# Selection, masked attention, dilated attention and output projection of two batches in one barrier-free program

### What is the reference?

```python
# A) sparse attention, 8 heads of 64: 4 indexer heads score every causal key
rel   = einsum('bqhd,bsd->bqhs', q_idx, k_idx)
score = einsum('bqhs,bqh->bqs', relu(rel), w_idx) * idx_scale
top_val, top_idx = top_k(where(causal, score, -inf), 256)
a = softmax(q . k[top_idx] * scale + bias) @ v[top_idx]
# B) dilated attention, 8 heads, (window, dilation) = (128,1), (512,4), (2048,16)
b = sum(num_p) / sum(den_p)          # three banded patterns, merged
# output
x + concat(a * silu(za), b * silu(zb)) @ w_out
```

### What does the change do?

The projection program is unchanged. The six programs after it become one, with no barrier inside. Both batches' A, B and F are streams of one call of `run`. K and V of A are no longer resident: for each query tile they are loaded again, two key blocks at a time, into four buffers. The large tiles are dealt to the four slots in fixed lists instead of one shared queue. A count may go one of three ways (ScalarE, VectorE with its accumulator, VectorE with TensorE fold), picked by modelled load. B works on one head pair at a time, two query blocks at once, and moves values and results in slices of 130 columns instead of 520. Two multiplications of F move to GpSimd, and all stores of A, B and F to the sync queue.

```diff
-        for b in range(NB):
-            with contextlib.ExitStack() as st:
-                KaT = sb("KaT_s", [128, 4, S], BF16)
-                VA = sb("VA_s", [128, NT, 520], BF16)
-                NQ = 3
+            NQ, NKV, NVB = 2, 4, 4
+            Kr = [sb(f"Kr{j}", [128, 4, 256], BF16) for j in range(NKV)]
+            Vr = [sb(f"Vr{j}", [128, 2, 520], BF16) for j in range(NKV)]
-                queue = {True: list(range(NT - 1, NSMALL - 1, -1)), False: list(range(2, NSMALL)) + [1, 0]}
+            queue = [[(b, i) for b in range(NB) for i in range(NT - 1 - j, NSMALL - 1, -4)] for j in range(4)]
+            queue.append([(b, i) for b in range(NB) for i in list(range(2, NSMALL)) + [1, 0]])
...
+            def costs(way, n):
+                if way == "act":
+                    return {"act": 0.5 + 0.000833 * n}
+                if way == "dve":
+                    return {"dve": 0.27 + 0.00105 * n}
+                return {"dve": 0.65 + 0.00052 * n, "pe": 0.00045 * n}
+            def pick(n):
+                load = {k_: P.busy[k_] - base[k_] + due[k_] for k_ in due}
+                top = max(load.values())
+                price = {k_: math.exp((load[k_] - top) / SPREAD) for k_ in due}
+                way = min(("act", "dve", "fold"), key=lambda y: sum(price[k_] * c_ for k_, c_ in costs(y, n).items()))
...
+            def kv_ld():
+                for j in range(NJ):
+                    yield lambda: j < len(order)
+                    b, i = order[j]
+                    for c in range(0, i + 1, 2):
+                        yield lambda: state["kvl"] < state["kvu"] + NKV
+                        kr, vr = Kr[state["kvl"] % NKV], Vr[state["kvl"] % NKV]
+                        w = min(2, i + 1 - c)
+                        yield DM("sp", _dma(kr[:, :, 0:128 * w], ka_v[b][:, :, c * 128:(c + w) * 128]), [dKa], [kr])
+                        yield DM("sp", _dma(vr[:, 0:w, :], Va_d[b, c * 128:(c + w) * 128, :].rearrange("(t p) f -> p t f", p=128)), [dVa], [vr])
+                        state["kvl"] += 1
...
-                P.run([select(s, s < 4) for s in (4, 0, 1, 2, 3)] + [att_ld(), att_qk(), att_ex(), att_pv()])
-                P.barrier()
-                P.flush()
...
+            def b_work(w):
+                pbf, rs_ = pbB[w], resB[w]
+                while bq["next"] < NB * 4 * NU:
...
+                    yield lambda: bq["hp"] >= k and state["bl"] > n and not all(pheld)
+                    pk = take(pheld, lg)
...
+                    yield AC(1.02, _act(pbf[:], pl[:], ACTF.Exp, scale=0.125), [pl], [pbf], (), 0.1)
...
+                    yield DM("sp", _dma(dst, rs_[:]), [rs_], [], [bresd[b]])
...
+            def f_work(w):
+                for b in range(NB):
+                    if w == 0:
+                        yield lambda: bq["out"][b] == 4 * NU
...
+                        yield lambda: len(fready[b]) > n
+                        t = fready[b][n]
...
+            P.run([ki_ld()] + [select(s, s < 4) for s in (4, 0, 1, 2, 3)] + [att_ld(), kv_ld(), att_qk(), att_ex(), att_pv(),
+                                                                            b_ld(), bv_ld(), b_work(0), b_work(1), f_work(0), f_work(1)])
+            P.flush(final_tokens=P.dma_last)
```

More of the change, by code:

```diff
@@ new lines, in build, with take, count @@
+        with contextlib.ExitStack() as st:
+            sb = mk(st)
+            kiT2 = sb("kiT2", [128, S], BF16)
+            NSEL = 5
+            NSMALL = 11
+            WIDE = [S - 128 * j for j in range(4)] + [128 * NSMALL]
+            NQ, NKV, NVB = 2, 4, 4
+            scb = [sb(f"sc{j}", [128, WIDE[j]], F32) for j in range(NSEL)]
+            nmb = [sb(f"nm{j}", [128, S], FP8) for j in range(5)] + [sb(f"nms{j}", [128, 128 * NSMALL], FP8) for j in range(2)]
+            rbuf = [sb(f"rbuf{j}", [128, 1024], F32) for j in range(2)]
+            pbuf = [sb(f"pbuf{j}", [128, 1024], BF16) for j in range(2)]
+            Kr = [sb(f"Kr{j}", [128, 4, 256], BF16) for j in range(NKV)]
+            Vr = [sb(f"Vr{j}", [128, 2, 520], BF16) for j in range(NKV)]
+            Qi = [sb(f"Qi{j}", [128, 8, 128], BF16) for j in range(NQ)]
+            qii = [sb(f"qii{j}", [128, 4, 128], BF16) for j in range(NSEL)]
+            Gi = [sb(f"Gi{j}", [128, 8, 64], BF16) for j in range(NQ)]
+            pvs = [sb(f"pvs{j}", [128, 2, 4, 65], F32) for j in range(2)]
+            rden = [sb(f"rden{j}", [128, 2, 4, 1], F32) for j in range(2)]
+            t1 = sb("t1", [128, 2, 4, 64], F32)
+            mixed = [sb(f"mixed{j}", [128, 2, 4, 64], BF16) for j in range(2)]
+            cntb = [sb(f"cnt{j}", [128, 1], F32) for j in range(NSEL)]
+            negmb = [sb(f"negm{j}", [128, 1], I32) for j in range(NSEL)]
+            candb = [sb(f"cand{j}", [128, 1], I32) for j in range(NSEL)]
+            stepb = [sb(f"step{j}", [128, 1], I32) for j in range(NSEL)]
+            preb = [sb(f"pre{j}", [128, 1], I32) for j in range(NSEL)]
+            sgnb = [sb(f"sgn{j}", [128, 1], F32) for j in range(NSEL)]
+            upb = [sb(f"up{j}", [128, 30], F32) for j in range(NSEL)]
+            backb = [sb(f"back{j}", [128, 30], I32) for j in range(NSEL)]
+            QWo = sb("QWo", [128, 8192], BF16)
+            Qb = QWo[:].rearrange("p (h s) -> p h s", h=2)
+            Wo = QWo[:].rearrange("p (c n) -> p c n", c=8)
+            Kbt = sb("Kb", [128, S], BF16)
+            Kb = Kbt[:]
+            KbT = [T(Kbt[:, j * 2048:(j + 1) * 2048]) for j in range(2)]
+            xf = KbT
+            xv = [Kbt[:, j * 2048:(j + 1) * 2048].bitcast(F32) for j in range(2)]
+            EBh = sb("EBh", [128, 3, 512], BF16)
+            Vb2 = [sb(f"Vb{j}", [128, 2, 130], BF16) for j in range(NVB)]
+            pbB = [sb(f"pbB{j}", [128, 1024], BF16) for j in range(2)]
+            resB = [sb(f"resB{j}", [128, 2, 130], F32) for j in range(2)]
+            mix = [sb(f"mix{j}", [128, 1024], BF16) for j in range(2)]
+            rr = [[sb(f"rr{j}_{q}", [128, 8, 65], F32) for q in range(3)] for j in range(2)]
+            gb = [sb(f"gb{j}", [128, 8, 64], BF16) for j in range(2)]
+            rdf = [sb(f"rdf{j}", [128, 8, 1], F32) for j in range(2)]
+            mixT = pbB
+            lg = [T(pair[0]), T(pair[1])]
+            pv_ps = T(pair[2])
+            bank = [T(pair[3][:, j * 512:(j + 1) * 512]) for j in range(2)]
+            for z_ in qii + Qi:
+                P.op("pool", lambda e, z_=z_: e.memset(z_[:], 0.0), writes=[z_], cost=0.9)
+            NJ = NB * NT
+            state = {"done": 0, "ld": 0, "ki": 0, "ex": 0, "pv": 0, "kvl": 0, "kvu": 0, "bl": 0}
+            queue = [[(b, i) for b in range(NB) for i in range(NT - 1 - j, NSMALL - 1, -4)] for j in range(4)]
+            queue.append([(b, i) for b in range(NB) for i in list(range(2, NSMALL)) + [1, 0]])
+            held = [False, False]
+            pheld = [False, False]
+            ring = []
+            scoring = []
+            scored = [0] * NB
+            due = {"act": 0.0, "dve": 0.0, "pe": 0.0}
+            base = {k_: P.busy[k_] for k_ in due}
+            SPREAD = 150.0
+            free_nm = {True: list(range(5)), False: [5, 6]}
+            nm_of = {}
+            order = []
+            mixd = [[T(None) for i in range(NT)] for b in range(NB)]
+            bresd = [T(None) for b in range(NB)]
+            fready = [[] for b in range(NB)]
+            qa_v = [QaT_d[b].rearrange("(c hh p) s -> hh p c s", hh=2, p=64) for b in range(NB)]
+            qi_v = [qiT_d[b].rearrange("(c hh p) s -> hh p c s", hh=2, p=64) for b in range(NB)]
+            ka_v = [KaT_d[b].rearrange("(c p) s -> p c s", p=128) for b in range(NB)]
+            pairs = [(i + 2) // 2 for i in range(NT)]
+            def take(hold, tiles):
+                k = min((x for x in range(2) if not hold[x]), key=lambda x: P.when("pe", [], [tiles[x]], []))
+                hold[k] = True
+                return k
+            def count(way, s, n, nm_, s1, rd):
+                sc, cnt = scb[s], cntb[s]
+                if way == "act":
@@ L672, in count_act @@
                     yield AC(0.5 + 0.000833 * n, _act(nm_[:, :n], sc[:, :n], ACTF.Sign, bias=s1, scale=-1.0, accum=cnt[:, 0:1]),
                              [sc] + rd, [nm_, cnt], (), 0.4)
[L674 to L680, removed]
@@ L765, in att_qk @@
-                def att_qk():
-                    for j in range(NT):
-                        yield lambda: state["ld"] > j
-                        i = order[j]
-                        nm_ = nmb[nm_of[i]]
-                        Q_ = Qi[j % NQ]
-                        for c in range(i + 1):
+                    settle(way, n)
+                    return
+                if way == "dve":
+                    yield DV(0.27 + 0.00105 * n, _ts(nm_[:, :n], sc[:, :n], s1, None, ALU.is_ge, ALU.add, accum=cnt[:, 0:1]),
+                             [sc] + rd, [nm_, cnt], (), 0.4)
+                    settle(way, n)
+                    return
@@ new lines, in count @@
```

(197 more changed lines are left out.)

434 lines of the change are left out of this document (88 added, 346 removed).

### Where does the old version spend its time?

How to read it: one execution, slowest core, us unless ns; L and a number is a source line. 1 busy time by engine, 2 the same in 40 slices (tenths; PEclk the granted TensorE clock), 3 DMA queues, 4 the chain that set the end, 5 groups by cost and what they waited for, 6 DMA issues and landing times. The chain is left out here.

```text
span 7022.2 us, 133230 instructions; the slowest of 8 cores (6933.0 to 7022.2 us)
## 1 busy us (share of the span) xinstructions
PE 5222.2 (74%) x40236; PEld 3250.6 (46%) x40236; DVE 4077.9 (58%) x5542; ACT 4295.0 (61%) x5635; POOL 3423.9 (49%) x6698
## 2 busy tenths in 40 slices
PE   6989988855677777777757765667777777774866
PEld 2333334413455555555536531445555555553742
DVE  4332233357777676777516456777767767751745
ACT  4655566656777676676538415777766667653831
POOL 3222122248766666676531105876665767652110
PEclk8888799968899999999979586899999999997868
DMA  7322222230100000000014494010000000002458
GB/s 217 121 90 73 71 79 83 71 125 5 40 16 29 18 26 16 26 25 21 17 48 158 145 289 152 6 39 16 27 20 23 23 25 24 22 12 79 150 179 275
DMA packets 253182, 505.61 MB, mean 72 GB/s; under 512 B 82304, under 2 KB 147744, under 8 KB 244288
## 3 DMA queue, kind: packets, MB, share of 16 engines
q1 hardware_dynamic: 195584, 323.51, 15.9%
q0 software_dynamic: 56896, 173.58, 6.7%
HBM read 321.34 MB, written 175.62 MB: 71 GB/s over the span
## 5 line engine op out<-in xcount | busy, mean ns | idle before, releaser
L298 DVE TENSOR_SCALAR nm_u<-sc_u,cand_u 128x2944 fp8e5<-128x2944 f32 (+17 forms) x930 | 1563.8, 1686 | 410.4 <-POOL cand_u L302 382.3
L298 POOL TENSOR_SCALAR step_u<-cnt_u,up_u 128x1 int32<-128x1 f32 x1800 | 1293.9, 721 | 1006.3 <-DVE cnt_u L252 645.0
L248 PE MATMUL pair<-nm_u,ident_u 128*128 128x256 fp8e5 (+1 forms) x10126 | 1345.9, 287 | 517.1 <-DVE nm_u L298 460.6
L248 PEld LDWEIGHTS pair<-nm_u,ident_u 128*128 128x128 bf16 x10126 | 1005.7, 103 | 797.7 <-issue 626.2
L287 ACT ACTIVATE pbuf_u<-pair 128x1024 bf16<-128x1024 f32 x1056 | 1051.6, 1018 | 482.7 <-PE pair L248 472.9
L287 ACT ACTIVATE nm_u<-sc_u,cand_u 128x2048 fp8e5<-128x2048 f32 (+17 forms) x372 | 1007.0, 2707 | 451.7 <-POOL cand_u L302 245.0
L248 PE MATMUL pair<-ident_u,nm_u 128*128 128x512 bf16 x1848 | 731.7, 396 | 247.4 <-ACT pbuf_u L287 230.0
L248 PE MATMUL pair<-Qi_u,KaT_s_u 128*128 128x256 bf16 x4224 | 844.2, 283 | 0.2
L306 DVE SCALAR_TENSOR_TENSOR sc_u<-rbuf_u,wi_all_u,sc_u 128x1024 f32<-128x1024 f32 (+7 forms) x640 | 707.7, 1106 | 197.0 <-ACT rbuf_u L287 173.2
L302 POOL TENSOR_TENSOR pre_u<-cand_u,back_u 128x1 int32<-128x1 int32 x1800 | 739.7, 415 | 124.6 <-POOL cand_u L302 3.7
L252 DVE TENSOR_REDUCE cnt_u<-pair 128x1 f32<-128x256 f32 x1156 | 476.8, 418 | 472.8 <-PE pair L248 459.4
(11 more groups left out here) (113 smaller groups left out, 6699.6 us busy)
## 6 DMA issues: line engine op xcount, KB each, us to landing
Bres<-res_u POOLq DMA_DIRECT2D x192, 260.0 KB, 2.4
rr_u<-Bres SPq DMA_DIRECT2D x192, 260.0 KB, 7.5
xs_u<-x SPq DMA_DIRECT2D x64, 512.0 KB, 4.6
xf_u<-x SPq DMA_DIRECT2D x64, 512.0 KB, 5.3
out<-ot_u POOLq DMA_DIRECT2D x64, 512.0 KB, 6.8
vt_u<-Vb SPq DMA_DIRECT2D x192, 130.0 KB, 2.3
wst_u<-w_in SPq DMA_DIRECT2D x8, 2048.0 KB, 11.9
Va<-vst_u POOLq DMA_DIRECT2D x64, 130.0 KB, 2.4
```

Of the source, the lines that this page charges most:

```text
L248: return lambda e: e.matmul(o, lhsT=l, rhs=r, start=start, stop=stop, skip_group_check=True)
L298: return lambda e: e.tensor_scalar(out=o, in0=i, scalar1=s1, scalar2=s2, op0=op0, **kw)
```

### What were the times without the change?

| what | value |
|---|---|
| median of 3 runs | 6972.35 us (6971.42 to 7016.05) |
| profiled execution, its own time | 7023.83 us |
| its span, slowest core | 7022.2 us |
| busy PE / PE weight loads | 5222.2 / 3250.6 us |
| busy DVE / ACT / POOL | 4077.9 / 4295.0 / 3423.9 us |
| mean granted TensorE clock of that core | 0.881 |
| HBM read / written | 321.34 / 175.62 MB |

### What did the forecast say?

No engine was full; stretches waited on their own chains, kept apart by barriers. Merged, TensorE at 85% takes 4580 us; 1600 + 4580 plus some 20 us of drain gives 6200 us, 8 in 10 between 5880 and 6600.

### What happened to the run time?

Change in run time: -5.2%.

| what | before | after |
|---|---|---|
| median, us | 6986.75 (6971.42 to 7016.05, 4 runs) | 6617.51 (6595.77 to 6672.6, 4 runs) |
| profiled execution, its own time, us | 7023.83 | 6672.6 |
| span of the slowest core, us | 7022.2 | 6670.8 |
| busy PE / DVE / ACT / POOL, us | 5222.2 / 4077.9 / 4295.0 / 3423.9 | 5244.0 / 3982.7 / 4228.2 / 3357.7 |
| HBM read, MB | 321.34 | 583.42 |

The ratio is 0.9479, 95% interval 0.9404 to 0.9553: the change makes the kernel 5.2% faster, by 369 us. The forecast was 6200 us with a range up to 6600, so 772 us of gain were expected and a little under half of that came.

What follows compares the result with a forecast made beforehand.

Steps and rivals of the forecast that it cites:

- the overlap: After the first 1600 us: B and F lie in A's gaps, and six separate fills and drains are removed.
- little besides the overlap would change: In the 5422 us after the first 1600: little work vanishes, TensorE's 3893 us of work carried over.
- 85% of TensorE over the whole merged part: Merged program: TensorE held at 85% instead of 72%, so its 3893 us of work take 4580 us.
- 20 us of last drain: End of the merged program: some 20 us added after the 1600 + 4580 us.
- A round of one chain: Selection's dependent counts: if a round takes 12 us, slot 0's chain of 372 counts alone takes 4464 us.
- the chain that might end alone: Slot 0 in selection: six large tiles a batch, 372 dependent counts, 4464 us, close to the sum.
- streamed keys and values are mostly hidden: A's loads: 1604 us of value transfers and keys about as much again, hidden while prefetch works.
- Its worst case: A's streamed keys and values: transfers take 3200 of 4600 us at worst.
- direct counts would take folds off TensorE: Selection's counts: the direct VectorE count can take some folds off TensorE, the fullest engine; no size given.

### Why was the prediction right in direction and wrong in size?

**The main cause of the gain is the overlap, and it was forecast.** With A, B and F held in a row inside the merged program, and everything else of the change kept, the kernel took 8044 us; with the overlap 6596 us; before the change 6961 us. So overlap is worth 1448 us, and the changed parts themselves cost 1084 us. Only their difference, 364 us, is seen from outside. The run in a row also kept the cheaper counts and had no barriers, so neither of these is the gain.

**Wrong: that little besides the overlap would change.** The forecast took the work over at its old price. Busy time is indeed the same (TensorE 5244.0 against 5222.2 us). But with the parts in a row B took 539 us a batch where it had taken 296, F 352 where it had taken 248, and A 193 us more, all of it at its end with one chain alone. So the same busy time lies in longer chains; fewer buffers and loads that aren't ahead are the likely reasons, and for F the wait for its loads is shown. The forecast's sum had no term for that.

**Wrong: 85% of TensorE over the whole merged part.** This is the step that failed. It carried the number: 3893 us of TensorE work at 85% and 20 us of last drain made the 6200 us. In the dense stretches it nearly held: 83% in 2500 to 3300 and in 4500 to 6000 us. Over all it was (5244.0 - 1277.6 - 48.2) / (6670.8 - 1600) = 77%. At 85% the 3918 us take 4610 us; they took 5071. By stretches the 461 us are, each as its length minus its TensorE time / 0.85:

| stretch, us | TensorE busy | lost against 85% |
|---|---|---|
| 1600 to 2500, first tiles | 682.6 | 97 |
| 2500 to 3500, dense | 835.8 | 17 |
| 3500 to 4500, change of batches | 707.8 | 167 |
| 4500 to 6000, dense | 1246.1 | 34 |
| 6000 to 6671, last tiles and last F | 446.0 | 146 |

Core 1 of the same execution, which ended 96 us earlier, gives 86, 18, 199, 28 and 138 us. So two thirds of the loss or more lie at the change of batches and at the end, where the forecast had a filled stretch and 20 us of drain.

So the barriers went, but two seams stayed in the streams' own conditions. One: with one buffer for the indexer's keys and the lowest slot always first in turn, selection did 27 and 49 rounds in 200 us (core 1) instead of 100; first come, first served brought 90 and 74, and 73 us. Two: F of the last batch waits for all of B, ran its 32 tiles nearly alone for 380 us, and waited 141 to 167 us of it for B's results; loading them ahead brought 58 us. Both together gave 6450 us, 147 us less, inside the range that was forecast. The remaining 250 us to 6200 lie by the table in the first tiles, in the rest of the two seams, and in what the dense stretches lack of 85%; no run took these apart.

**TensorE was the wrong yardstick, though its number came near.** 1056 extra matmuls, some 222 us of TensorE work, raised the time by 40 us (98 in a second execution, whose cores 4 to 7 had only some 40). TensorE isn't the limit at 83%. What remains is the chains of counts with their hand-overs and the two PSUM pairs that scoring, attention, B and F share. Which of these two it is wasn't tried.

**Right about the rounds, wrong about the slot.** A round of one chain was put at 12 us; 342 rounds in the 800 us of 2500 to 3300 on five chains are 11.7 us. But slot 0, which has six large tiles a batch and so 372 counts, was named as the chain that might end alone. It was slot 3, with five tiles a batch, since every lower slot went before it.

**Right that streamed keys and values are mostly hidden.** 583.42 instead of 321.34 MB are read. With all but the first loads left out the kernel took 6481 to 6501 us, 96 to 115 us less. The forecast counted nothing for this; it is about a quarter of what was missing. Its worst case, 3200 us of transfers, took the keys at the values' 48.6 us a load; the trace before has 35.1 us for them, which makes 2760.

**Wrong: that direct counts would take folds off TensorE.** 149 counts after the first of each tile went the direct way (121 small, 28 large; 26 small ones did so before), but the fold matmuls are 11236 (11182 + 54) after and 11214 (10126 + 1088) before, busy 1482 and 1501 us: nothing was relieved, as ScalarE lost some large counts to VectorE with fold.

### What carries over to other kernels?

Removing barriers joins stretches only where the streams' own conditions let them: list each "all of X before any of Y" that is left (a single buffer, a shared buffer, a last reduction) and price what runs beside it. When parts are rebuilt with fewer buffers to fit side by side, forecast their time alone as well; holding them in a row again is a cheap run that gives both terms. An engine at 83% can still have slack: add harmless work to it before calling it the limit.

### What did the runs show of the hardware that was not expected?

In B alone, with nothing beside it, in the run with the parts in a row, the granted TensorE clock was 0.52 of the full 2.4 GHz for 400 us (core 1), close to the lower of its two levels, 1.2 GHz, though TensorE was busy 244.63 of 400 us. It had been 0.96 in dense A, with some 153 of 200 us busy, and fell to 0.68 and then 0.54 when TensorE had only 87.15 and 85.85 of 200 us. The Trainium skill, page "TensorE: Matmul & The Clock Gate", Part 1, says that the array runs at 1.2 or 2.4 GHz by how busy it has been; the trace agrees. So thin stretches cost more than their idle time: in the merged kernel B ran beside A at 0.96.

The GpSimd operation between two counts on 128 x 1 elements took 278 ns at least, 302 in the median and 4092 at most, mean 763, in the kernel after. In the run with the parts in a row, while one chain was alone (7000 to 7200 us), it took 288 to 320 ns:

```profile
L298 POOL TENSOR_SCALAR step_u<-cnt_u,up_u x1800: 278/302/4092, 1572.2 to 6454.7; 128x1 int32<-128x1 f32 x180
```

```profile
L298 POOL TENSOR_SCALAR step_u<-cnt_u,up_u x45: 288/298/320, 7000.5 to 7199.5; 128x1 int32<-128x1 f32 x45
```

The long ones begin while VectorE works. Core 5 of the kernel after, start and length in us:

```profile
2500.65 1.97 DVE L298 TENSOR_SCALAR nm_u<-sc_u,cand_u 128x3328 fp8e5<-128x3328 f32 x1 [0.88 <-POOL cand_u L302]
2500.97 1.81 POOL L298 TENSOR_SCALAR step_u<-cnt_u,up_u 128x1 int32<-128x1 f32 x1
...
2504.02 0.30 POOL L298 TENSOR_SCALAR step_u<-cnt_u,up_u 128x1 int32<-128x1 f32 x1
```

The first step ends 0.16 us after the count of another chain that ran on VectorE when it began; at the second VectorE was idle. The timeline of core 1 from 2500 to 3300 us shows 255 such steps singly. The 75 that began with VectorE idle, and nothing starting on it in the next 0.3 us, took 0.29 to 0.32 us, and so did 19 that began while it summed a fold out of PSUM (0.28 to 0.30). The 83 that began during such a large count took 1.44 us in the mean, and 25 that began while it added up scores from two SBUF inputs 1.00. The Trainium skill, page "GPSIMD Engine Reference", section 1, states that GpSimd shares its SBUF interfaces with VectorE and contends with VectorE instructions that run in a two-port mode or read two SBUF inputs. The trace fits that; which mode an instruction ran in isn't in it, and no run took VectorE's part alone away. So a GpSimd step in a chain is not a fixed price: the counts of the other chains stretch it.
